# Latent parts split earlier, stacked operands in other places, and the differential factor computed by GpSimd

**Profile.** The page is one execution under the profiler, slowest core; times in us unless marked ns, Lnnn a source line. Parts: engine busy times, 40 slices in busy tenths (PEclk is TensorE's granted clock), DMA queues, the critical chain, the costliest instruction groups (busy, mean ns, idle before and its releaser), DMA issues.

```text
span 3173.4 us, 39571 instructions
## 1 busy us (share of the span) xinstructions
PE 3063.6 (97%) x14351; PEld 2446.8 (77%) x14351; DVE 1821.1 (57%) x2690; ACT 1283.3 (40%) x2077; POOL 223.1 (7%) x232
## 2 busy tenths in 40 slices
PE   8999999999999999999978999999999998799998
PEld 6776677888888888877756888888888776588887
DVE  8368797455543555346886555355553677755532
ACT  4337765243332333233474333333332427533322
POOL 1013200010000000010201000100000021000001
PEclk9999999999999999999999999999999999899999
DMA  5340033333333333343322333333333323233332
GB/s 147 88 125 1 15 93 113 100 93 93 99 93 100 93 99 97 93 121 78 78 54 73 106 93 90 103 97 95 93 98 101 99 67 72 65 98 93 100 94 65
DMA packets 520756, 283.57 MB, mean 89 GB/s; under 512 B 40139, under 2 KB 511039, under 8 KB 520370
## 3 DMA queue, kind: packets, MB, share of 16 engines
q1 hardware_dynamic: 513154, 262.77, 29.4%
q0 software_dynamic: 5088, 17.35, 1.8%
q10 hardware_dynamic: 2384, 1.71, 0.2%
HBM read 268.11 MB, written 4.24 MB: 86 GB/s over the span
## 4 chain that ended last, share of the span: by engine, by line
PE 88%; DVE 7%; issue 2%; ACT 1%; DMA 1%; SPq 1%; ACTq 0%; DVEq 0%; POOLq 0%; POOL 0%
PE bank L388 25%; PE bank L390 25%; PE bank L389 25%; PE bank L1033 3%; PE bank L1009 2%; PE bank L990 2%; PE bank L2707 1%; PE bank L1000 1%; DVE wlo L364 1%; DMA swapped<-ntmp 1%; PE bank L1039 1%; DVE xc L2124 0%; PE bank L412 0%; DVE std L2906 0%; PE bank L413 0%
## 5 line engine op out<-in xcount | busy, mean ns | idle before, releaser
L388 PE MATMUL bank<-hhi,whi 128*128 128x512 f32 (+1 forms) x2440 | 974.1, 399 | 5.3 <-issue 2.4
L390 PE MATMUL bank<-hlo,whi 128*128 128x512 f32 (+1 forms) x2440 | 950.8, 390 | 0.0
L389 PE MATMUL bank<-hhi,wlo 128*128 128x512 f32 (+1 forms) x2440 | 950.4, 389 | 0.0
L364 DVE TENSOR_TENSOR wlo<-raw,whi 128x1024 fp32r<-128x1024 f32 x485 | 607.9, 1256 | 552.4 <-ACT whi L357 543.5
L357 ACT CAST whi<-raw 128x1024 fp32r<-128x1024 f32 x485 | 505.2, 1047 | 400.2 <-PE bank L390 380.7
L388 PEld LDWEIGHTS bank<-hhi,whi 128*128 128x128 f32 (+1 forms) x2440 | 457.5, 187 | 117.1 <-issue 18.8
L389 PEld LDWEIGHTS bank<-hhi,wlo 128*128 128x128 f32 (+1 forms) x2440 | 457.6, 188 | 105.8 <-issue 12.1
L390 PEld LDWEIGHTS bank<-hlo,whi 128*128 128x128 f32 (+1 forms) x2440 | 457.3, 187 | 97.4
L388 PE MATMUL bank<-uhi,whi 128*128 128x512 f32 x880 | 343.0, 390 | 0.0
L390 PE MATMUL bank<-ulo,whi 128*128 128x512 f32 x880 | 342.4, 389 | 0.0
L389 PE MATMUL bank<-uhi,wlo 128*128 128x512 f32 x880 | 342.4, 389 | 0.0
(11 more groups left out here) (488 smaller groups left out, 3480.9 us busy)
## 6 DMA issues: line engine op xcount, KB each, us to landing
raw<-in_ffn_w_gate SPq DMA_DIRECT2D x88, 512.0 KB, 3.8
raw<-in_ffn_w_up SPq DMA_DIRECT2D x88, 512.0 KB, 3.6
raw<-in_w_in SPq DMA_DIRECT2D x78, 512.0 KB, 3.7
raw<-in_ffn_w_down SPq DMA_DIRECT2D x64, 512.0 KB, 3.9
raw<-in_w_out SPq DMA_DIRECT2D x24, 512.0 KB, 4.1
raw<-in_ffn_w_down SPq DMA_DIRECT2D x32, 384.0 KB, 3.4
raw<-in_w_gate SPq DMA_DIRECT2D x22, 512.0 KB, 3.8
raw<-in_w_up SPq DMA_DIRECT2D x22, 512.0 KB, 3.6
```

The costliest lines, as they stand in the source:

```text
L364: k.nc.vector.tensor_tensor(k.wlo[:, slot, :], k.raw[:, slot, :], k.whi[:, slot, :].bitcast(F32), ALU.subtract)\
L388: mm(out, whi, hi(kc), start=start and i == 0, stop=False)
L389: mm(out, wlo, hi(kc), start=False, stop=False)
L390: last = mm(out, whi, lo(kc), start=False, stop=stop and i == kcs - 1)
```

**Old kernel.**

| what | value |
|---|---|
| median of 3 runs | 3174.76 us (3174.6 to 3175.68) |
| the profiled execution's own time | 3175.17 us, span 3173.4 us |
| busy TensorE / VectorE / ScalarE / GpSimd | 97% / 57% / 40% / 7% of the span |
| 1600 to 1628 us (first layer, shared-key steps) | TensorE 26.74, VectorE 23.49 us busy |
| 1628 to 1640 us (differential steps begin) | TensorE 6.04, VectorE 9.25 us busy, granted clock 0.69 |
| 1650 to 1660 us (differential steps) | TensorE 6.52, VectorE 9.68 us busy, granted clock 1.00 |
| 1660 to 1670 us (differential steps) | TensorE 5.42, VectorE 9.72 us busy, granted clock 1.00 |
| 2687 to 2738 us (second layer, the same steps) | TensorE 32.80, VectorE 41.87 us busy, granted clock 0.80 |
| GpSimd, mean of one operation | add of 128x512: 1293 ns, of 128x256: 735 ns; tensor with scalar, 128x512: 1513 ns |

**Reference program.**

```python
def diff_attention(q, k, v, lam, t5_table):
    ...
        logits = jnp.einsum('bqhmd,bkhmd->bhmqk', qb, k, preferred_element_type=jnp.float32) * scale + bias[None, :, None]
        p = jax.nn.softmax(logits, axis=-1)
        w = (p[:, :, 0] - lam * p[:, :, 1]).astype(v.dtype)
        return jnp.einsum('bhqk,bkhd->bqhd', w, v)
```

**Change tried.** Three things are changed. The first latent head is split into buffers of the stage before, ahead of the last projection's result and not behind it. The split parts get sixteen tiles in place of eight, laid over the neighbourhood mixer's inputs too, so that the second differential head's operands are stacked without waiting for the shared-key scores, and the second pair of heads is split at step 40 and not 49. VectorE computes the reciprocal only; GpSimd multiplies it to the factor; and VectorE joins after one more minimum.

```diff
 def attention(...):
...
-        def share(t):
-            i, p, e, u = twins.index(t), t // 8, steps[t]["head"], steps[t]["tile"]
+        def invert(t):
             col = second[:, t % 8:t % 8 + 1]
             dve.wait_ge(*k.exp_done.at(last_sub[t] + 1))
             nc.vector.reciprocal(col, col).then_inc(*k.shares.up())
-            dve.wait_ge(*k.shares.at(share_at(i) + 1))
-            nc.vector.scalar_tensor_tensor(out=col, in0=total[:, p % 4, u, e:e + 1], scalar=minus, in1=col,
-                                           op0=ALU.mult, op1=ALU.mult).then_inc(*k.shares.up())
-            if by_dve(i):
-                one, two = tile(first[t])[:, 0:width[t]], tile(first[t] + 1)[:, 0:width[t]]
-                dve.wait_ge(*k.shares.at(share_at(i) + 2))
-                nc.vector.scalar_tensor_tensor(out=one, in0=two, scalar=col, in1=one, op0=ALU.mult, op1=ALU.add)\
-                    .then_inc(*k.shares.up())
+
+        def join(t):
+            i = twins.index(t)
+            one, two = tile(first[t])[:, 0:width[t]], tile(first[t] + 1)[:, 0:width[t]]
+            dve.wait_ge(*k.share_scaled.at(i + 1))
+            nc.vector.scalar_tensor_tensor(out=one, in0=two, scalar=second[:, t % 8:t % 8 + 1], in1=one,
+                                           op0=ALU.mult, op1=ALU.add).then_inc(*k.p_joined.up())
...
             for t in twins:
                 if end_of(t) + per == s:
-                    share(t)
+                    invert(t)
+                if end_of(t) + per + 1 == s:
+                    join(t)
...
     def _(pool):
         for i, t in enumerate(twins):
...
+            p, e, u = t // 8, steps[t]["head"], steps[t]["tile"]
+            col = second[:, t % 8:t % 8 + 1]
+            pool.wait_ge(*k.shares.at(i + 1))
+            nc.gpsimd.tensor_scalar(col, col, total[:, p % 4, u, e:e + 1], minus, ALU.mult, ALU.mult)\
+                .then_inc(*k.share_scaled.up())
 def mix(k, w, l):
...
-            parted = qk.enter_context(nc.sbuf_tensor(k.name("parted"), [P, 8, T], F32R, align_bytes=LINE))
+            parted = qk.enter_context(nc.sbuf_tensor(k.name("parted"), [P, 16, T], F32R, align_bytes=LINE))
 def mixers(...):
...
-    apart = [parted[:, i, :] for i in range(8)]
+    latent_slot = [early, slot[1], slot[0], slot[1]]
+    apart = [parted[:, 8 + i, :] for i in range(8)]
+    over_values, over_near = ([parted[:, 4 * e + i, :] for i in range(4)] for e in range(2))
...
-    diff_parts = [apart[0:2] + apart[6:8], apart[2:6]]
-    heads = [slot[1], slot[0], apart[0:2] + apart[6:8], slot[1]]
+    diff_parts = [apart[0:2] + apart[6:8], over_values]
+    heads = [slot[1], over_near, apart[0:2] + apart[6:8], slot[0]]
...
         pool.wait_ge(*loaded)
+        pool.wait_ge(*k.qk_done.at(6))
...
             sp.wait_ge(*k.parted.at(1 + h // 2))
-            sp.wait_ge(*k.qk_done.at((16, 48, 24, 60)[h]))
+            if h != 1:
+                sp.wait_ge(*k.qk_done.at((16, None, 24, 48)[h]))
...
-        if t in (30, 49):
+        if t in (30, 40):
             c = 0 if t == 30 else 1
-            dve.wait_ge(*k.qk_done.at(48 if c else 24))
+            dve.wait_ge(*(k.pv_done.at(8) if c else k.qk_done.at(24)))
 def mixer_inputs(...):
...
+    first_parts = [scales[0][:, :], four(backm, 0), four(backm, 4), four(back, 0)]
...
+            if s == 2 * UNITS - 1:
+                for x, to in ((qB, 0), (kB, 2)):
+                    nc.vector.tensor_copy(first_parts[to][0:MD], x[0:MD, 0, :]).then_inc(*k.latent_hi.up())
...
-            if s == 2 * UNITS:
-                for x, to in ((qB, 0), (kB, 2)):
-                    nc.vector.tensor_copy(k.hhi[0:MD, to, :], x[0:MD, 0, :]).then_inc(*k.latent_hi.up())
...
```

More of the change, by code:

```diff
@@ L962, in copied @@
         return (k.pt_moved if on_dve[t] else k.pt_copied).at(done)
[L964 to L968, removed]
     def joined(t):
-        i = twins.index(t)
-        return k.shares.at(share_at(i) + 3) if by_dve(i) else k.p_joined.at(sum(not by_dve(v) for v in range(i + 1)))
+        return k.p_joined.at(twins.index(t) + 1)
     def turnable(t):
@@ L2304, in mix @@
                 lat_parts = [sb(n, [P, 3, T], F32R, lat_mem) for n in ("lat_hi", "lat_lo")]
-            vA, vC, vB, vD = (qsb(n, [P, tiles, heads, HD]) for n, tiles, heads in
-                              (("vA", 8, 4), ("vC", TB, 4), ("vB", TB, 4), ("vD", TB, 2)))
-            qA, kA, qC, kC = (qsb(n, [P, 2, T]) for n in ("qA", "kA", "qC", "kC"))
+            vC, vB, vD = (qsb(n, [P, TB, heads, HD]) for n, heads in (("vC", 4), ("vB", 4), ("vD", 2)))
+            qC, kC = (qsb(n, [P, 2, T]) for n in ("qC", "kC"))
             qD, kD = qsb("qD", [P, 2, T]), qsb("kD", [P, T])
@@ L2310, in mix @@
             with ExitStack() as latent_mem:
+                vA = sb("vA", [P, 8, 4, HD], F32, latent_mem)
+                qA, kA = (sb(n, [P, 2, T], F32, latent_mem) for n in ("qA", "kA"))
                 qB, kB = (sb(n, [P, 4, T], F32, latent_mem) for n in ("qB", "kB"))
                 with ExitStack() as mem:
-                    mixer_inputs(k, w, l, (qA, kA, vA), (qB, kB, vB), (qC, kC, vC), (qD, kD, vD), lat_parts, lam, gain,
-                                 lambda name, shape, dt=F32: sb(name, shape, dt, mem))
-            parted = qk.enter_context(nc.sbuf_tensor(k.name("parted"), [P, 8, T], F32R, align_bytes=LINE))
+                    early = mixer_inputs(k, w, l, (qA, kA, vA), (qB, kB, vB), (qC, kC, vC), (qD, kD, vD), lat_parts, lam,
+                                         gain,
+                                         lambda name, shape, dt=F32: sb(name, shape, dt, mem))
+            parted = qk.enter_context(nc.sbuf_tensor(k.name("parted"), [P, 16, T], F32R, align_bytes=LINE))
             ytok = sb("ytok", [P, TB, D], side="right")
             with ExitStack() as mem:
-                mixers(k, mem, l, (qA, kA, vA), (qB, kB, vB), (qC, kC, vC), (qD, kD, vD), parted, lam, ytok)
+                mixers(k, mem, l, (qA, kA, vA), (qB, kB, vB), (qC, kC, vC), (qD, kD, vD), parted, early, lam,
+                       ytok)
         yhi, ylo = (out_mem.enter_context(nc.sbuf_tensor(k.name(n), [P, KC, T], F32R, align_bytes=PAGE))
@@ L2324, in mix, with mixers @@
         handover(k, pe_waits=False)
-def mixers(k, mem, l, near, latent, diff, shared, parted, lam, ytok):
+def mixers(k, mem, l, near, latent, diff, shared, parted, early, lam, ytok):
     nc = k.nc
@@ L2416, in latent_head @@
         def latent_head(h):
-            hi, lo, khi, klo = (x[0:MD] for x in slot[h % 2])
+            hi, lo, khi, klo = (x[0:MD] for x in latent_slot[h])
             parts([(qB[0:MD, h, :], hi, lo), (kB[0:MD, h, :], khi, klo)], k.latent_split)
@@ L2435, in splits @@
             latent_head(1)
-        if t in (5, 7):
-            dve.wait_ge(*k.qk_done.at(t + 1))
-            latent_head(2 if t == 5 else 3)
+        if t == 5:
+            latent_head(2)
+        if t == 7:
+            dve.wait_ge(*k.qk_done.at(8))
+            latent_head(3)
         if t in (9, 17):
@@ L2467, in latent_step @@
     def latent_step(h, u):
-        qhi, qlo, khi, klo = (x[0:MD] for x in slot[h % 2])
+        qhi, qlo, khi, klo = (x[0:MD] for x in latent_slot[h])
         tile = slice(u * P, (u + 1) * P)
@@ L2587, in mixer_inputs @@
     KR, UQ, UKV, VALUES, UNITS = 7, 8, 9, 17, 22
-    into, back = sb("into2", [P, 14 + PAD, NORM2_HEADS]), sb("back2", [P, 14, P], F32R)
-    intom, backm = sb("intom", [P, 8 + PAD, NORM2_HEADS]), sb("backm", [P, 8, P], F32R)
-    scales = [sb("rparts", [P, T], F32R) for _ in range(2)]
+    scales = [sb("rparts", [P, T], F32R)]
+    backm, back = sb("backm", [P, 8, P], F32R), sb("back2", [P, 14, P], F32R)
+    into, intom = sb("into2", [P, 14 + PAD, NORM2_HEADS]), sb("intom", [P, 8 + PAD, NORM2_HEADS])
+    scales.append(sb("rparts", [P, T], F32R))
+    four = lambda table, at: table[:, at:at + 4, :].rearrange("p n c -> p (n c)")
+    first_parts = [scales[0][:, :], four(backm, 0), four(backm, 4), four(back, 0)]
     cos, sin, rot = sb("cos", [P, T]), sb("sin", [P, T]), sb("rot", [P, P])
@@ L2836, in _ @@
                 dve_splits(k, dve, n0 + min(u, UNITS - 1) + AHEAD)
+            if s == 2 * UNITS - 1:
+                for x, to in ((qB, 0), (kB, 2)):
+                    nc.vector.tensor_copy(first_parts[to][0:MD], x[0:MD, 0, :]).then_inc(*k.latent_hi.up())
+                for i, (x, to) in enumerate(((qB, 0), (kB, 2))):
+                    dve.wait_ge(*k.latent_hi.at(i + 1))
+                    nc.vector.tensor_tensor(first_parts[to + 1][0:MD], x[0:MD, 0, :], first_parts[to][0:MD].bitcast(F32),
+                                            ALU.subtract)
             if end and u not in (UQ, UKV):
@@ L2953, in mixer_inputs @@
     handover(k)
+    return first_parts
 Y_ORDER = (0, 1, 2, 3, 6, 7, 4, 5)
@@ L3153, in signal @@
             return k.signals[-1]
-        k.shares, k.p_joined, k.p_scaled = signal("shares"), signal("p_joined"), signal("p_scaled")
```

(1 more changed line is left out.)

**After the run.** Change in run time: +0.26%.

The changed kernel took 3183.37 us (median of 20 runs, 3175.16 to 3187.12), the kernel before 3174.86 us (20 runs, 3171.04 to 3176.80): a ratio of 1.0026, 95% interval 1.002 to 1.0033. It is slower by 8.5 us. The profiled execution of the changed kernel took 3176.71 us and had a span of 3174.9 us, so it is one of the quicker ones, and its rows understate what the others lost.

The account below looks back on a forecast made before the run. The differential steps were taken as a loop through VectorE, which fills that stretch. Per layer 6.2 + 1.26 - 3.3 = 4.2 us, twice 8.4 us, were to be won: 3166.5 us, range 3156 to 3174.

Parts of the forecast that it names:

- the later join makes the next minimum wait for turn, weighing and new scores: Differential steps: only a minimum and a reciprocal, 0.85 us, would cover about 3.0 us of turns, weighing and new scores.
- Its price, 3.3 us a layer: Differential steps: waits growing 5.4 us in four weighing steps and 1.9 us in others, against 4 us saved, per layer.
- the change removes the wait for the second head's stacked operands and the first split from the path, 6.2 and 1.26 us a layer: Mixing stages: early stack saves 4.5 us plus 1.7 us behind the weighing; first latent head's split leaves the path, 1.26 us.
- VectorE saves the factor, 0.25 us a step: Differential steps: each loses VectorE's factor, 0.22 us plus a gap, 4 us in 16 steps.
- it might end slower if GpSimd answers too late: Differential joins: GpSimd's answer 0.6 us too late for each of 32 joins gives 3185 us; chance of slower 0.10.

**Why the prediction was wrong.**

The main cause: with the join one minimum later, VectorE and TensorE wait for each other in a closed loop that holds the turn, the weighing and the next scores, and every piece of it that runs at TensorE's lower clock is then lost in full. The join part cost 20.8 us: the whole change took 3183.4 us, and with the old join alone put back (VectorE computes the factor and joins at once) 3162.6 us. Set against the kernel before as measured beside each (3174.9 and 3174.0 us) it is 20.0 us; the rest of the change won 11.5 us, so the sum is a loss of 8.5 us where a gain of 8.4 us was forecast.

**That the later join makes the next minimum wait for turn, weighing and new scores: right.** With VectorE computing the factor itself and only the join late, the kernel took 3186.2 us, as slow as the whole change; with the scores moved ahead of the weighing and nothing else, 3163.5 us. The long waits stood behind the weighings, as forecast.

**Its price, 3.3 us a layer: this is the step that failed, a term too small by a factor of three.** The prediction priced every piece of the loop from rows at a granted clock of 1.00, the weighing at 1.95 us, and held the clock fixed. At that clock the sum was about right. With four extra products in each step, which nothing reads and which kept the clock at 1.00, the late join took 3165.1 us and the old join 3157.5 us: 7.6 us, or 3.8 us a layer. From the first join to the last it was 42.64 against 38.83 us in the first layer.

What the price left out is the clock. Without the extra products the granted clock from the first join to the last was 0.81 and 0.70 in the two layers with the late join, and 0.80 and 0.80 with the old one, so it falls with either. With the old join VectorE has enough other work: a plain step took 2.33 us at either clock, and a step across a weighing at most 5.07 us against 3.46. In the loop a plain step went from 2.45 to 3.11 us, and a step across a weighing from 4.53 to 6.06 and 7.02 us. Keeping TensorE busy won 18.3 us with the late join (3183.4 to 3165.1) and 5.1 us with the old one (3162.6 to 3157.5). The difference, 13.2 of the join part's 20.8 us, goes with the clock, by the medians of these four kernels. Their profiled executions show less of it, for the changed kernel's was one of the quicker ones (3176.7 us) and the old join's the slowest of six (3165.6 us): there the extra products shortened the way from the first join to the last by 3.9 and 8.05 us with the late join, and by 3.8 and 3.7 us with the old one. The rows of before already had a weighing of 3.68 us at a clock of 0.69, right behind a wait of TensorE, and the prediction used it, but only for the wait that would go away. That TensorE's waits go with the lower clock is shown by filling them; how much waiting it takes was not tried.

The Trainium skill, "TensorE: Matmul & The Clock Gate", section "HAM oscillation — how this bites in real kernels", describes a kernel whose bursts of matmuls are shorter than the DMA waits between them, so that each burst meets a slow array again, and counts the slow time as a cost of its own. The waits here are for VectorE and shorter than those it describes, but the trace agrees in kind: in a plain step of the changed kernel at full clock TensorE works about 1.1 us (turn and scores) and waits 1.3 us, and the granted clock over 51 us of the second layer was 0.71, against 1.00 when the waits were filled.

**That the change removes the wait for the second head's stacked operands and the first split from the path, 6.2 and 1.26 us a layer: the waits went, the gain was smaller.** Forecast were 14.9 us for both layers, measured 11.5 us, with the old join put back. From the first join to the last took 45.98 and 47.55 us in the two layers before, and 42.58 and 42.59 us in that kernel: 3.4 and 5.0 us won. The clock has a part in what is missing: with the extra products holding it at 1.00 the same stretch took 38.83 and 38.85 us, and in the first layer the step across the third weighing 3.46 us in place of 5.06. In front of the differential steps, from VectorE's work on the last projection's result to the first join, took 76.68 and 76.07 us before and 75.78 and 75.55 us in that kernel: 0.9 and 0.5 us won of 1.26.

The early split can also run into another gate, as the profiled execution of the changed kernel shows for the first layer: the split and a granted clock of 1.00 in place of 0.78 from 1560 to 1570 brought the first neighbourhood scores 3.65 us forward (1582.71 to 1579.06), but their bias tables, which a DMA and GpSimd make, were done only 1.1 us earlier (1583.50 to 1582.42), and VectorE stood there 3.9 us, where before it stood 1.4:

```profile
DVE rinv L1111 <- POOL nabias L2367: 3.9, 1, 3.9
```

With the old join put back that clock was 0.75 in the profiled execution, the scores came at 1582.61, and nothing waited for the tables, so they do not explain the smaller gain of that kernel.

The second pair's split, 2.1 us of VectorE, had stood in the shadow of the stack wait; moved to step 40 it lies in front of the differential steps. It seems to have fallen into idle time there: VectorE was busy 25.18 of the 28 us from 1600 to 1628 with the old join, against 23.49 before, and the way to the first join was not longer. What its place alone costs was not tried.

**That VectorE saves the factor, 0.25 us a step: true, and without effect.** In the loop VectorE waits for TensorE; GpSimd's 0.34 us for the column fell into that wait. Even at full clock a plain step took 2.45 us, against 2.33 with the old join, where the forecast had it 0.1 us shorter; that the price at full clock still came out near 3.3 us is in part luck.

**That it might end slower if GpSimd answers too late: the side was right, the mechanism was not.** GpSimd's operation took 0.34 us, and from the reciprocal's start to the join's start it was 0.63 us. With GpSimd's factor and the join at once the kernel took 3165.8 us, 3.2 us above the old join. The strongest way to a slower kernel was the clock, and it was not named.

**What to carry to other kernels.**

Before an operation is moved behind another one, list what waits for it on the other engines and count how much work its own engine has left until it needs the answer; here two minima and a whole share (reciprocal, factor and join) had covered turn, weighing and scores, and one minimum and a reciprocal did not. Price the pieces of a new loop at the lower clock as well: a loop that makes TensorE wait in each turn may run in part at 1.2 GHz, and then everything in it is longer (here a step across a weighing took up to 7.02 us and not 4.53). Where an early start only reaches a table that another engine has not finished, its gain ends there, so look for the next gate before counting it.

**What the runs showed of the hardware.**

How far short waits move the time was not expected: in the profiled changed kernel TensorE's longest wait from 1627 us until its clock fell at about 1650 us was 1.72 us. Over the 20 runs of the changed kernel the mean granted clock lay between 0.982 and 0.988, and the time followed it: 3184.5 to 3187.1 us in the five runs at 0.982, 3176.2 us at 0.987 and 3175.2 us at 0.988. With TensorE's waits filled by extra products the seven runs of the same kernel had 0.993 to 0.994 and lay within 3.7 us (3163.2 to 3166.9). The Trainium skill, "TensorE: Matmul & The Clock Gate", section "What's actually happening", says that the gate has two states, of 1.2 and 2.4 GHz. The trace agrees in its durations: the same weighing of 16 products took 1.95 us or 3.68 us, with others between that fell partly in either state.

Four extra products a step, 128 in all, work that nothing reads, made the kernel with the old join 5.1 us quicker and the one with the late join 18.3 us.

A GpSimd operation on one column (128x1, two scalar operands) took 0.34 us, against 0.22 us on VectorE, and the way from VectorE through GpSimd and back 0.63 us, against 0.45 us for VectorE alone.
